# Order of scores and mask addition on VectorE in the mLSTM and SSD steps, and PSUM banks of the SSD decay rows

## The edit

In both branches VectorE makes the scores of step r ahead of the mask addition of step r+2, where it had made them behind it. In SSD the decay rows go into banks 0 and 7 by turns, where all had gone into bank 0, and so each waits for the mask addition two steps before it and no longer for the one just before it. The mLSTM decay rows stay in bank 2.

```diff
@@ -468,6 +468,7 @@
         OUT_BANKS = (4, 5, 0, 1, 0, 1, 0, 1)
+        DECAY_BANKS = (0, 7)
         COST = {"fm": 42, "tm": 42, "mod": 10, "turn": 5}
@@ -1105,7 +1106,7 @@
                 def decay(r):
-                    spread(8 + r, 64 + 32 * (r % 2) + r // 2, 0, 8 + r)
+                    spread(8 + r, 64 + 32 * (r % 2) + r // 2, DECAY_BANKS[r % 2], 7 + r)
@@ -2161,7 +2162,7 @@
                    neg[:, d:d + 1, :].to_broadcast([P, NT, P]),
-                   ps[2 if r < 8 else 0][:, 0:T].rearrange("p (a b) -> p a b", b=P), ALU.add).then_inc(pr_x, 1)
+                   ps[2 if r < 8 else DECAY_BANKS[r % 2]][:, 0:T].rearrange("p (a b) -> p a b", b=P), ALU.add).then_inc(pr_x, 1)
@@ -2226,9 +2227,9 @@
                 for r in range(8):
+                    scores(r, ps[3], r // 2 + 1)
                     if r < 6:
                         exps(r + 2, r % 2)
-                    scores(r, ps[3], r // 2 + 1)
                     weights(r)
@@ -2316,9 +2317,9 @@
                 for r in range(16):
+                    scores(8 + r, ps[2], 5 + r // 8, 64 + 32 * (r % 2) + r // 2)
                     if r < 14:
                         exps(10 + r, r % 2)
-                    scores(8 + r, ps[2], 5 + r // 8, 64 + 32 * (r % 2) + r // 2)
                     if r in (2, 5, 8):
                         skipped(r // 3)
```

## The computation

```python
# mLSTM, per head and direction
dlog = where(causal, b[t] - b[s] + ig[s], -inf)
s = exp(dlog - m_t) * (q @ k.T)
num = s @ v + w_inter * (q @ c_in)
# SSD, per head and direction
seg = where(causal, a[t] - a[s], -inf)
cb = C @ B.T
y = (exp(seg) * cb) @ (x * dt) + decayed C @ h_in
```

## The kernel as it stood

| | |
|---|---|
| median of 3 runs | 2319.7 us (2313.07 to 2321.48) |
| profiled execution, its time | 2312.96 us |
| its span | 2311.2 us |
| granted TensorE clock, mean | 0.978 of full speed |
| TensorE busy | 2164.2 us (94%) |
| VectorE busy | 1382.6 us (60%) |
| ScalarE busy | 903.5 us (39%) |
| GpSimd busy | 1177.2 us (51%) |
| chain that ended last | PE 79%, DVE 10%, ACT 5%, issue 3% |

### One profiled run, no edit

One profiled execution on the slowest core, in us unless ns is written; L12 is line 12 of the kernel. 1 busy time (PEld: TensorE's weight loads), 2 busy tenths in 40 slices (PEclk: granted clock), 3 DMA queues, 4 the chain that ended last, 5 costly groups with the idle time before them and its releaser, 6 DMA issues.

```text
span 2311.2 us, 32352 instructions
## 1 busy us (share of the span) xinstructions
PE 2164.2 (94%) x12346; PEld 2064.7 (89%) x12346; DVE 1382.6 (60%) x2133; ACT 903.5 (39%) x1376; POOL 1177.2 (51%) x500
## 2 busy tenths in 40 slices
PE   4999998999998998999999999899998999999997
PEld 2899998889978998999989999898888889899997
DVE  4478776665664575785157879594657447645422
ACT  4433236433443526322263322633344443543222
POOL 5655566543333555655556555563324336465552
PEclk8999999999999999999999999999999999999999
DMA  7456674323232343664446668433232323344442
GB/s 279 146 199 198 217 234 137 119 82 92 89 93 79 91 124 138 200 200 155 128 130 199 200 195 288 164 118 93 73 99 86 99 73 113 107 145 124 123 123 69
DMA packets 95730, 324.68 MB, mean 140 GB/s; under 512 B 11120, under 2 KB 17392, under 8 KB 95088
## 3 DMA queue, kind: packets, MB, share of 16 engines
q1 hardware_dynamic: 88272, 313.06, 42.4%
q10 hardware_dynamic: 7328, 9.83, 1.3%
HBM read 318.65 MB, written 4.20 MB: 140 GB/s over the span
## 4 chain that ended last, share of the span: by engine, by line
PE 79%; DVE 10%; ACT 5%; issue 3%; DMA 2%; POOL 1%; SPq 0%; DVEq 0%; ACTq 0%; POOLq 0%
PE ps L715 20%; PE ps L717 20%; PE ps L716 20%; PE ps L865 2%; PE ps L866 2%; PE ps L867 2%; PE ps L916 2%; POOL wlo L682 1%; ACT x L1303 1%; PE ps L1151 1%; PE ps L1128 1%; DVE mprod L1811 1%; PE ps L1153 1%; PE ps L1152 1%; ACT whi L1227 1%
## 5 line engine op out<-in xcount | busy, mean ns | idle before, releaser
L682 POOL TENSOR_TENSOR wlo<-raw,whi 128x1024 fp32r<-128x1024 f32 (+2 forms) x496 | 1177.0, 2383 | 1096.6 <-ACT whi L1227 1071.1
L1227 ACT CAST whi<-raw 128x1024 fp32r<-128x1024 f32 (+1 forms) x496 | 511.7, 1036 | 843.6 <-DMA raw<-in_w_f 421.8
L715 PE MATMUL ps<-h_hi,whi 128*128 128x384 f32 x2176 | 738.2, 339 | 13.0 <-DVE vb L1832 5.1
L717 PE MATMUL ps<-h_hi,wlo 128*128 128x384 f32 x2176 | 731.6, 336 | 0.0
L716 PE MATMUL ps<-h_lo,whi 128*128 128x384 f32 x2176 | 731.5, 336 | 0.0
L715 PEld LDWEIGHTS ps<-h_hi,whi 128*128 128x128 f32 x2176 | 412.1, 189 | 20.1 <-POOL wlo L682 8.2
L716 PEld LDWEIGHTS ps<-h_lo,whi 128*128 128x128 f32 x2176 | 412.3, 189 | 1.0 <-issue 1.0
L717 PEld LDWEIGHTS ps<-h_hi,wlo 128*128 128x128 f32 x2176 | 411.7, 189 | 0.0
L1811 DVE SCALAR_TENSOR_TENSOR mprod<-mrow,ps 128x1024 f32<-128x1024 f32 x208 | 253.2, 1218 | 7.4
L715 PE MATMUL ps<-act_hi,whi 128*128 128x384 f32 x704 | 235.8, 335 | 3.6 <-DVE vb L1832 3.6
L717 PE MATMUL ps<-act_hi,wlo 128*128 128x384 f32 x704 | 235.2, 334 | 0.0
(11 more groups left out here) (303 smaller groups left out, 2664.7 us busy)
## 6 DMA issues: line engine op xcount, KB each, us to landing
raw<-in_w_f SPq DMA_DIRECT2D x192, 512.0 KB, 3.6
raw<-in_w_in SPq DMA_DIRECT2D x152, 512.0 KB, 3.6
mrow<-in_w_row SPq DMA_DIRECT2D x104, 512.0 KB, 4.5
raw<-in_w_down SPq DMA_DIRECT2D x64, 512.0 KB, 3.6
raw<-in_w_down SPq DMA_DIRECT2D x32, 384.0 KB, 3.2
raw<-in_w_branch SPq DMA_DIRECT2D x24, 512.0 KB, 3.5
raw<-in_w_mod SPq DMA_DIRECT2D x16, 512.0 KB, 6.4
raw<-in_w_out SPq DMA_DIRECT2D x16, 512.0 KB, 3.5
```

The source lines that it names most:

```text
L682: nc.gpsimd.tensor_tensor(wlo[s][:, 0:w], raw[s][:, 0:w], whi[s][:, 0:w].bitcast(F32), ALU.subtract).then_inc(w_split, 1)
L715: mm(out, hi_, xh[:, xc, :], start=start and n == 0, stop=False)
L717: last = mm(out, lo_, xh[:, xc, :], start=False, stop=stop and n == len(chunks) - 1)
L1227: act.copy(whi[s][:, 0:w], raw[s][:, 0:w]).then_inc(w_hi, 1)
```

## Expected

TensorE bounds the kernel, busy for 2164.2 of 2311.2 us. 17.1 + 2.1 + 1 = about 20 us come off its path, 1 to 2 us are kept back: 2319.7 - 18.7 = 2301 us, range 2293 to 2312.

## Timing with the edit

Run time went down by 1.3%.

| | before | after |
|---|---|---|
| median | 2317.7 us (2313.07 to 2321.48, 4 runs) | 2285.15 us (2282.55 to 2290.8, 4 runs) |
| ratio, with 95% interval | | 0.9872 [0.9854, 0.9890] |
| profiled execution, its time | 2312.96 us | 2282.55 us |
| its span | 2311.2 us | 2280.8 us |
| mean granted clock | 0.978 | 0.981 |

The change is faster by 1.28%, about 29.7 us of 2317.7 by the ratio (32.6 us between the medians). A fourth run of the kernel before moved its median from the 2319.7 us of the forecast to 2317.7 us.

A forecast was written before the change was run, and what follows sets the result against it.

The forecast's parts named there:

- The mechanism: SSD steps without fill: the exponentials are finished long before, so scores put first run during the preceding fill; 17.1 us of waits.
- the sum, 17.1 + 2.1 + 1, about 20 us: TensorE's path: SSD score waits 17.1 us, second decay row 2.1 us, mLSTM 1 us, about 20 us off.
- The mLSTM term, 1 us: mLSTM steps: small score waits, at most 0.55 us a wait to be had, say 1 us in all.
- The reserve of 1 to 2 us for waits that reappear: Whole kernel: 1 to 2 us of the expected gain kept back for waits that reappear.
- The strongest way to the other side: 14 SSD steps without fill, 16 mLSTM steps: delayed exponentials cost about 0.5 us each, 2335 us; slower by over 0.5%: 0.03.
- The forecast's other ground: Pair of SSD steps without fill: TensorE 1.6 us, VectorE 0.55 + 0.95 us a step, so VectorE stays abreast.

## Review

### Why the forecast had the cause right and the size wrong

- **The main cause.** The gain comes from the SSD steps (one step is one head in one direction, and the sixteen of a layer make a stretch of 71.0 us), where TensorE no longer waits for the scores, the product of the exponentials and the query-key product that VectorE makes. It had paused six times a layer for 1.42 us, because VectorE made the mask addition of a later step first, and that one needs decay rows which TensorE had only just written. Putting the scores first alone, with one bank, took each SSD stretch from 71.0 to 58.9 us and the kernel to 0.9933 of its time; with the two banks for the decay rows as well, the stretch was 56.3 us, and the kernel took 0.9872 of its time with the whole change and 0.9900 with the mLSTM order put back. The mechanism, that the exponentials are long done and the scores can run during the preceding fill, was forecast and is what the trace shows: the scores for the product at 718.79 us were made at 714.26 us, and TensorE waits for nothing in the SSD stretch after.

- **The step that failed: the sum, 17.1 + 2.1 + 1, about 20 us.** It was to be the idle time taken off TensorE's path: 17.1 us of waits for the SSD scores, 2.1 us at the second decay row and 1 us in mLSTM. It priced a pause by the idle time in the profile. The SSD stretches alone gave 29.4 us. Three amounts were missing or too small:

  | per layer | forecast | measured |
  |---|---|---|
  | six waits for the scores | 8.5 us (6 x 1.42) | 10.1 us (6 x 1.69) |
  | pause at the second decay row | 1.05 us | 1.3 us |
  | TensorE's clock | nothing | 3.1 us |
  | sum | 9.6 us | 14.5 us of 14.7 |

  The first two are what a stop of a pipelined stream of matmuls costs beyond its idle time: from one start to the next 1.75 us instead of 0.17, and 0.11 us more over the next six products.
  The third was not looked for, though the trace of the kernel before shows it: the granted clock was 0.95 in both SSD stretches, with two pieces of 3.4 us each at half clock in the first, and is 1.00 after. That the pauses bring these about is shown by the kernel before with eight useless matmuls put into each pause: its scores came no sooner, the products started as late as ever (1.76 us behind the decay row), and the stretches fell from 71.0 to 67.9 and 68.0 us at a clock of 1.00. With work added it took 0.9977 of the time of before.
  The Trainium skill, page "TensorE: Matmul & The Clock Gate", section "A second HAM failure mode: psum-queue depth-cycling", describes a TensorE that idles briefly and often between groups of matmuls, so that its clock swings between the two levels. The trace agrees: pauses of 1.42 us, six in a stretch of 71.0 us, went with a granted clock of 0.95.

- **The mLSTM term, 1 us.** It came to nothing: with the new order in mLSTM alone the ratio was 1.0003 [0.9981, 1.0025]. Over both layers the waits for the scores shrank from 2.1 to 0.5 us and those for the carried state (which VectorE updates once a step) grew from 9.2 to 10.2 us. The forecast had given the second wait as 1.3 us, because its window ended at 640 us and another of 2.3 us comes behind that in the same steps, and it had said that the order doesn't touch it. These waits came to 10.2 us in all three kernels whose mLSTM steps have the new order, and to 9.0 and 9.5 us with the SSD part alone and with the banks alone. That a product released earlier only met the next wait sooner is a reading that no run isolates.

- **The reserve of 1 to 2 us for waits that reappear.** None reappeared in the SSD steps: TensorE is busy for all 56.3 us of each stretch. The rest of the kernel moved along, as was forecast: 2169.2 us of the span lay outside the two stretches before and 2168.2 us after.

- **The strongest way to the other side**, later exponentials that TensorE catches up with, did not happen: the scores made from a mask addition that was put off were done at 722.17 us, and TensorE took them up at 724.99 us, behind 24 matmuls of projection fill. Each unfilled step here (one with no projection matmuls between its decay rows and its product) comes behind a filled one. The forecast's other ground, that two unfilled steps in a row would leave VectorE abreast, was misread: it added up durations of matmuls that overlap (1.6 us), where an unfilled step takes TensorE 1.02 us from start to start (718.36 to 719.38) and mask addition and scores take VectorE 1.25 us (725.19 to 726.44, from one mask addition to the next). No such pair occurs here.

- **The banks.** They were said to let rows be written early and to remove one pause a layer. That held, and they are worth 2.6 us a layer beside the new order: 1.3 us at the second decay row and 0.22 us in each of six unfilled steps, whose next decay row otherwise waits until the mask addition has read the one bank. Alone they are worth nothing: 1.0021 of the time of before, since the other pauses stay and the clock fell to 0.93 and 0.91 in the SSD stretches.

What stays open: with mLSTM put back the ratio was 0.9900 and for the whole change 0.9872, with overlapping intervals. The two kernels' SSD stretches are equal (56.3 us), and so is the part of the second layer from the first mLSTM decay row to the SSD steps (123.2 and 123.3 us); the 6.4 us between their profiled spans lie almost wholly where neither part of the change acts. Likewise the kernel with mLSTM put back gained 23 us by its ratio and the one with a single bank 15.5 us, where their SSD stretches gave 29.4 and 24.2 us. Single runs of the kernel before, on that one chip, lie between 2307.23 and 2320.2 us, with granted clocks of 0.979 and 0.976; whether the missing 6 to 9 us are such a drift outside the SSD steps or an effect of the change no run here decides.

### What to carry to other kernels

When an engine that works in order feeds the bottleneck, give it first the operation whose inputs are ready and whose result is awaited, and only then the one that prepares a later step; then check that the buffer which the delayed operation frees isn't awaited in turn (here the second bank, 2.6 us a layer). Price a short, repeated pause of TensorE by the distance from start to start, not by the idle column, and ask for the granted clock of that very stretch: below 1.00, part of the busy time is to be had as well (here 3.1 us on 9.6 us of idle time).

### What the runs showed of the hardware

- Six pauses of 1.42 us in a stretch of 71.0 us, one every 7.9 to 15.7 us, went with pieces at half clock: the SSD stretch had a granted clock of 0.95, and 1.00 with the same waits filled by matmuls nobody reads.
- The clock doesn't follow the idle time alone. With the banks alone the idle time fell from 9.6 to 8.5 us (71.2 - 62.7) in the first stretch, and the granted clock fell too, from 0.95 to 0.93, in the second to 0.91. What decides how many such pieces fall into a stretch isn't settled here.
- Useless work can be worth its time: 96 more matmuls of 384 columns, all in places where TensorE stood still, and a ratio of 0.9977 [0.9964, 0.9989].
